# Context jobs moved in between the long jobs of the last block; lead reordered

### Which function is being tuned?

```python
shift, scale, gate = jnp.split(jax.nn.silu(c) @ w_ada[l] + b_ada[l], 3, axis=-1)
shift_c, scale_c, gate_c = jnp.split(jax.nn.silu(c_ctx) @ w_ada[l] + b_ada[l], 3, axis=-1)
h = rmsnorm(x, norm_w[l]) * (1.0 + scale[:, None]) + shift[:, None]
hc = rmsnorm(xc, norm_w[l]) * (1.0 + scale_c) + shift_c
p = h @ w_in[l]
pc = hc @ w_in[l, :, :HG_COLS]
qc, vc, kcf, gcf, kcb, gcb = hgrn_prep(pc, lb_f, lb_b)     # f = lb + (1 - lb) * sigmoid(z); k = 1 - f; g = log f
oc, s_f, s_b = bidir_scan(qc, kcf, kcb, vc, gcf, gcb, s0, s0)   # S_t = diag(f_t) S_{t-1} + k_t v_t^T
q, v, kf, gf, kb, gb = hgrn_prep(p[..., :HG_COLS], lb_f, lb_b)
o, _, _ = bidir_scan(q, kf, kb, v, gf, gb, s_f, s_b)
y = jnp.concatenate([hgrn_out(o, ...), conv_branch(p[..., HG_COLS:], conv_w[l])], axis=-1) @ w_out[l]
x = rmsnorm(x + gate[:, None] * y, final_norm_w)
```

### What was edited?

The list of jobs is interleaved: behind the long job of head h of the last pre block stand the two context jobs of head h - 1. The context block's norm, its load and the load of `wzb` move to earlier jobs, and counts that assumed the old order are derived from the list. In the lead, the three small loads come behind the first block's, the products of pieces 3, 5 and 6 stand ahead of the `columns` that wait for TensorE, the silu for TensorE comes behind those for the products, the first half of head 0's weights is asked for after piece 4 rather than 5, and heads 4 to 7 are asked for ahead of the carries of jobs 0 to 3 rather than behind those of jobs 1 to 4.

```diff
@@ -118,18 +118,17 @@
-        preps = [("pre", 3), ("pre", 2), ("pre", 1), ("pre", 0), ("own", 3), ("ctx", 0), ("own", 2), ("own", 1), ("own", 0)]
+        preps = [("pre", 3), ("pre", 2), ("pre", 1), ("pre", 0), ("ctx", 0), ("own", 3), ("own", 2), ("own", 1), ("own", 0)]
         NPREP = len(preps) - 1
-        tile_of = [0, 1, 0, 1, 0, None, 1, 0, 1]
+        tile_of = [0, 1, 0, 1, None, 0, 1, 0, 1]
         prep_of_pre = {b: p for p, (k, b) in enumerate(preps) if k == "pre"}
...
         P_CTX = [p for p, (k, b) in enumerate(preps) if k == "ctx"][0]
-        sq_jobs = {1: [2, 2, 2, 2, 3, 3, 3, 3], 2: [7, 7, 8, 8, 9, 9, 10, 10], 3: [12, 12, 13, 13, 14, 14, 15, 15], 4: [17, 17, 18, 18, 19, 19, 20, 20],
-                   5: [22, 22, 22, 23, 23, 23, 24, 24], 6: [26, 26, 27, 27, 28, 28, 29, 29], 7: [31, 31, 32, 32, 33, 34, 35, 36]}
+        sq_jobs = {1: [2, 2, 2, 2, 3, 3, 3, 3], 2: [7, 7, 8, 8, 9, 9, 10, 10], 3: [12, 12, 13, 13, 14, 14, 15, 15], 4: [17, 17, 17, 17, 18, 18, 18, 18],
+                   5: [20, 20, 21, 21, 22, 22, 23, 23], 6: [25, 25, 26, 27, 28, 28, 29, 30], 7: [34, 34, 35, 35, 36, 36, 37, 37]}
         rs_job = {p: sq_jobs[p][KD - 1] + 2 for p in sq_jobs}
-        ma_jobs = {1: [5, 5, 5, 5, 6, 6, 6, 6], 2: [12, 12, 13, 13, 14, 14, 15, 15], 3: [17, 17, 18, 18, 19, 19, 20, 20], 4: [22, 22, 23, 23, 24, 24, 25, 25],
-                   5: [26, 26, 27, 27, 28, 28, 29, 29], 6: [31, 31, 32, 32, 33, 33, 34, 34], 7: [38, 38, 39, 39, 40, 40, 41, 41]}
-
+        ma_jobs = {1: [5, 5, 5, 5, 6, 6, 6, 6], 2: [12, 12, 13, 13, 14, 14, 15, 15], 3: [17, 17, 18, 18, 19, 19, 20, 20], 4: [21, 21, 21, 21, 22, 22, 22, 22],
+                   5: [25, 25, 26, 27, 28, 28, 29, 30], 6: [32, 32, 33, 34, 34, 35, 36, 37], 7: [39, 40, 40, 41, 42, 43, 43, 44]}
         cx_order = [6, 7, 1, 3, 5]
@@ -155,17 +154,26 @@
-        jobs = [(h, 0, hTp[k % 2], 512, k, True) for k in range(NBP) for h in range(NH)]
-        for h in range(NH):
-            jobs += [(h, 0, hTc, T_CTX, NBP, True), (h, 1, hTc, T_CTX, NBP, False)]
+        jobs = [(h, 0, hTp[k % 2], 512, k, True) for k in range(NBP - 1) for h in range(NH)]
+        for h in range(NH + 1):
+            if h < NH:
+                jobs.append((h, 0, hTp[(NBP - 1) % 2], 512, NBP - 1, True))
+            if h > 0:
+                jobs += [(h - 1, 0, hTc, T_CTX, NBP, True), (h - 1, 1, hTc, T_CTX, NBP, False)]
         NJ = len(jobs)
         NJP = NBP * NH
+        job_at = {(h, d, k): n for n, (h, d, hT, N, k, own) in enumerate(jobs)}
+        N_CTX, N_BACK = job_at[(0, 0, NBP)], job_at[(0, 1, NBP)]
         def vidx(n):
-            return n if n < NJP else NJP + (n - NJP) // 2
+            h, d, hT, N, k, own = jobs[n]
+            return sum(jobs[i][5] for i in range(job_at[(h, 0, k)]))
         def last_job(i):
-            return i if i < NJP else NJP + 2 * (i - NJP) + 1
+            return max(n for n in range(NJ) if vidx(n) == i)
+
+        def carries(n):
+            return sum(jobs[i][4] < NBP for i in range(n + 1))
@@ -202,10 +210,6 @@
             e.dma_start(out=crow, in_=crow_d[:, :]).then_inc(S["d_cr"], 16)
-            e.dma_start(out=cv[:].rearrange("p a b -> p (a b)"), in_=cvec_d[:, :]).then_inc(S["d_c"], 16)
-            e.dma_start(out=badafm[:], in_=badafm_d[:, :]).then_inc(S["d_misc"], 16)
-            e.dma_start(out=normw[:], in_=normw_d[:, :]).then_inc(S["d_misc"], 16)
-
             def load_x(p):
@@ -228,15 +232,19 @@
             load_x(0)
+            e.dma_start(out=cv[:].rearrange("p a b -> p (a b)"), in_=cvec_d[:, :]).then_inc(S["d_c"], 16)
             for j in range(KD):
                 load_ss(j)
+                if j == 0:
+                    e.dma_start(out=badafm[:], in_=badafm_d[:, :]).then_inc(S["d_misc"], 16)
+                    e.dma_start(out=normw[:], in_=normw_d[:, :]).then_inc(S["d_misc"], 16)
             e.dma_start(out=lbl[:].rearrange("p a b c -> p (a b c)"), in_=lbl_d[:, :]).then_inc(S["d_lbl"], 16)
...
             e.wait_ge(S["d_pa5"], 16)
-            for p in [2, 3, P_CTX, 4, 6, 7, 8]:
+            for p in [2, 3, 4, 5, 6, 7, 8]:
                 load_x(p)
@@ -293,14 +301,14 @@
                     e.wait_ge(S[f"d_pa{h}"], 16)
-                if n == NJP + 1:
+                if n == N_BACK:
                     e.wait_ge(S["d_zb"], 16)
...
                         prepared(e, prep_of_pre[NBP - 1 - k], j)
-                    if n == NJP:
+                    if n == N_CTX:
                         prepared(e, P_CTX, j)
@@ -361,11 +369,11 @@
-            e.wait_ge(S["d_c"], 16)
-            e.activation(out=sc2[:], in_=cv[:], func=AF.Silu).then_inc(S["a_c"], 1)
             e.wait_ge(S["p_cb"], 1)
...
                 e.activation(out=cs[:, i // 2, (i % 2) * 512:(i % 2) * 512 + 512], in_=pb[i][:, :], func=AF.Silu).then_inc(S["a_cs"], 1)
+            e.wait_ge(S["d_c"], 16)
+            e.activation(out=sc2[:], in_=cv[:], func=AF.Silu).then_inc(S["a_c"], 1)
             for j in range(KD):
@@ -381,8 +389,8 @@
                     e.wait_ge(S["v_E"], n - 1)
-                    if n - 2 < NJP:
-                        e.wait_ge(S["g_cy"], n - 1)
+                    if jobs[n - 2][4] < NBP:
+                        e.wait_ge(S["g_cy"], carries(n - 2))
                 e.activation(out=sgp[n % 2][:, 0:N], in_=pb[n % 2][:, 0:N], func=AF.Sigmoid, scale=-1.0).then_inc(S["a_sg"], 1)
@@ -466,7 +474,7 @@
                     if 0 < k:
-                        e.wait_ge(S["g_cy"], NH * (k - 1) + h + 1)
+                        e.wait_ge(S["g_cy"], carries(job_at[(h, 0, k - 1)]))
                     e.tensor_tensor_scan(out=Ep[n % 2][:, 0:N][:, ::-1], data0=fp[n % 2][:, 514 - N:514][:, ::-1], data1=ones512[:, 0:N],
@@ -475,18 +483,23 @@
             e.wait_ge(S["v_nb"], 1)
-            product(1, 0, 0)
-            product(1, 1, 0)
-            for j in range(KD):
-                mult(0, j)
-            for j in range(KD):
-                if j in PEJ:
-                    columns(j)
-                else:
-                    if j > 1:
-                        product(j, 0, 0)
-                        product(j, 1, 0)
-                    products_done(j, 0)
+            for j in (1, None, 3, 5, 6, 7):
+                if j is None:
+                    for i in range(KD):
+                        mult(0, i)
+                    columns(0)
+                    products_done(1, 0)
+                    continue
+                product(j, 0, 0)
+                product(j, 1, 0)
+                if j == 3:
+                    columns(2)
+                    products_done(3, 0)
+                if j == 6:
+                    columns(4)
+                    products_done(5, 0)
+                    products_done(6, 0)
+            products_done(7, 0)
             e.wait_ge(S["d_lbl"], 16)
@@ -522,7 +535,7 @@
-            e.wait_ge(S["d_ss5"], 16)
+            e.wait_ge(S["d_ss4"], 16)
             e.dma_start(out=wpa[:, 0, 0].rearrange("p b c -> p (b c)"), in_=wpa_d[0, :, 0:KD * 128], max_dma_last_dim=4096).then_inc(S["d_pa0"], 16)
@@ -530,11 +543,11 @@
                 h, d, hT, N, k, own = jobs[n]
-                if n < NJP:
+                if n < 4:
+                    load_pa(4 + n)
+                if k < NBP:
                     e.wait_ge(S["v_E"], n + 1)
                     e.tensor_tensor(out=carry[:, h:h + 1], in0=Ep[n % 2][:, 0:1], in1=fp[n % 2][:, 1:2], op=ALU.mult).then_inc(S["g_cy"], 1)
-                if 1 <= n <= 4:
-                    load_pa(3 + n)
                 if n == 9:
@@ -544,10 +557,10 @@
                     e.dma_start(out=wh[1][:], in_=whd_d[1, :, :], max_dma_last_dim=4096).then_inc(S["d_wh1"], 16)
-                if n == 19:
+                if n == 22:
                     e.wait_ge(S["v_md"], 18)
                     e.dma_start(out=wc[1][:], in_=wcv_d[1, :, :], max_dma_last_dim=4096).then_inc(S["d_wc1"], 16)
-                if n == 23:
+                if n == 18:
                     e.wait_ge(S["v_md"], 14)
```

### Where does the old version spend its time?

How to read it: one execution, slowest core, us unless ns; L and a number is a source line. 1 busy time by engine, 2 the same in 40 slices (tenths; PEclk the granted TensorE clock), 3 DMA queues, 4 the chain that set the end, 5 groups by cost and what they waited for, 6 DMA issues and landing times.

```text
span 967.4 us, 21883 instructions; the slowest of 8 cores (959.9 to 967.4 us)
## 1 busy us (share of the span) xinstructions
PE 892.9 (92%) x6548; PEld 516.1 (53%) x6548; DVE 673.3 (70%) x1294; ACT 559.4 (58%) x942; POOL 327.6 (34%) x516
## 2 busy tenths in 40 slices
PE   7797989977887999999999999999999999699995
PEld 4664666756443555555555555555555555344442
DVE  1666888877556778888777777778778777445433
ACT  4265778886466566565665666656666566222231
POOL 0110100000112353544545436455354454333432
PEclk9999999998898999999999999999999999899998
DMA  8999478920310417026036044143143135725442
GB/s 246 236 189 246 60 153 174 163 66 24 96 48 8 102 29 99 18 38 89 18 43 86 18 64 63 24 72 51 23 72 51 28 56 87 153 93 163 148 139 102
DMA packets 62853, 87.99 MB, mean 91 GB/s; under 512 B 37521, under 2 KB 37521, under 8 KB 61713
## 3 DMA queue, kind: packets, MB, share of 16 engines
q1 hardware_dynamic: 47922, 57.22, 21.7%
q0 software_dynamic: 14816, 29.36, 21.5%
HBM read 99.15 MB, written 8.39 MB: 111 GB/s over the span
## 4 chain that ended last, share of the span: by engine, by line
PE 72%; DVE 7%; issue 6%; DMA 6%; ACT 6%; POOL 2%; SPq 0%; DVEq 0%; ACTq 0%; POOLq 0%
PE pb L693 40%; PE pb L820 8%; PE pb L700 5%; PE pb L321 4%; PE pb L307 4%; DMA s_wpa<-w_pa 2%; PE pb L260 2%; PE pb L730 1%; DMA s_wh<-w_ss 1%; DVE s_xt L410 1%; DMA s_hT_own<-w_out 1%; POOL s_wh L1308 1%; DVE s_Ep L470 1%; DMA s_ktF<-s_kh 1%; PE pb L248 1%
## 5 line engine op out<-in xcount | busy, mean ns | idle before, releaser
L693 PE MATMUL pb<-s_hT_own,s_wh 128*128 128x512 bf16 x1024 | 244.5, 383 | 4.4 <-ACT s_cgt L883 2.3
L693 PE MATMUL pb<-s_hT_own,s_wc 128*128 128x512 bf16 x1024 | 240.0, 383 | 7.1 <-ACT s_vh L920 4.5
L693 PEld LDWEIGHTS pb<-s_hT_own,s_wc 128*128 128x128 bf16 x1024 | 99.2, 99 | 119.3 <-issue 13.0
L693 PEld LDWEIGHTS pb<-s_hT_own,s_wh 128*128 128x128 bf16 x1024 | 98.3, 99 | 115.2 <-issue 10.8
L1257 POOL TENSOR_TENSOR s_ymixT<-s_acc,s_cgt 128x512 bf16<-128x512 f32 x32 | 40.7, 1271 | 224.0 <-DVE s_acc L1105 224.0
L820 PE MATMUL pb<-s_hT_own,s_ymixT 128*128 128x512 bf16 x384 | 90.3, 385 | 3.3 <-DMA s_hT_own<-w_out 3.3
L893 ACT ACTIVATE s_sg<-pb 128x512 f32<-128x512 f32 x64 | 38.2, 597 | 89.1 <-PE pb L693 89.1
L883 ACT ACT_TABLE_LOAD x32 | 41.1, 1283 | 69.3 <-PE pb L693 69.3
L307 PE MATMUL pb<-s_hTp,s_wpa 128*128 128x512 bf16 x256 | 63.8, 392 | 16.3 <-DMA s_wpa<-w_pa 12.7
L988 DVE SCALAR_TENSOR_TENSOR s_UF<-s_UF,s_rF,pb 128x128 f32<-128x128 f32 x120 | 41.7, 347 | 37.0 <-POOL s_SpF L1232 22.3
L1002 DVE SCALAR_TENSOR_TENSOR s_UG<-s_UG,s_rG,pb 128x128 f32<-128x128 f32 x120 | 41.5, 346 | 37.0 <-POOL s_SpG L1245 23.5
(11 more groups left out here) (177 smaller groups left out, 1677.8 us busy)
## 6 DMA issues: line engine op xcount, KB each, us to landing
s_wh<-w_hd POOLq DMA_DIRECT2D x8, 1280.0 KB, 13.0
s_xt<-x_pre SPq DMA_DIRECT2D x16, 512.0 KB, 10.4
s_wc<-w_cv POOLq DMA_DIRECT2D x8, 1024.0 KB, 11.5
s_xt<-x_own SPq DMA_DIRECT2D x16, 512.0 KB, 6.3
s_wc<-x_res SPq DMA_DIRECT2D x11, 512.0 KB, 3.6
out<-s_wc SPq DMA_DIRECT2D x11, 512.0 KB, 2.7
s_ymixT<-w_ga SPq DMA_DIRECT2D x8, 512.0 KB, 9.2
s_wpa<-w_pa POOLq DMA_DIRECT2D x7, 512.0 KB, 10.5
```

The lines of the kernel that those rows point to most:

```text
L693: mm = e.matmul(bank[:, :], lhsT=w[:, j, :], rhs=hT_own[:, b, j, :], start=(j == 0), stop=(j == KD - 1))
```

### How long did it take before?

| | us |
|---|---|
| median of 3 runs | 970.02 |
| three runs | 967.56, 970.02, 993.08 |
| profiled execution | 968.47 |
| its span on the slowest core | 967.4 |
| PE busy | 892.9 (92%) |
| VectorE busy | 673.3 (70%) |
| ScalarE busy | 559.4 (58%) |
| GpSimd busy | 327.6 (34%) |

### Did it help?

Run time stayed within half a per cent, up by 0.26%.

The changed kernel took 970.26 us, median of 20 runs, and the kernel before 967.93 us, median of the 20 runs beside them. The ratio is 1.0026 with a 95% interval of 1.0016 to 1.0035: 1.5 to 3.4 us slower. The profiled execution took 972.11 us, with spans of 961.1 to 971.1 us on the eight cores (before: 968.47 us, and 959.9 to 967.4 us). The ratio leaves out the executions in which some cores ran at a lower clock, up to 1100.15 us.

What follows compares the result with a forecast made beforehand. The prediction took TensorE to pace stage P, with some 74 us of work limiting the 89 us context stretch, and DMA-bound weights to limit the lead. It took 9 + 4 = 13 us off 970: 957 us, range 949 to 965 us.

Steps and rivals of the forecast that it cites:

- 4 us from the lead: Lead: reordered products save some 5 us, but weights bound next; lead and weights together bring about 4 us, not their sum.
- a long job between two short ones covers this ... 9 us gained: Context stretch of stage P: long jobs cover 14.2 us of waits for copied keys; 89 us become about 80 us.
- two thirds: Context stretch, 161 to 250 us: share expected of the way from 89 us to the limit of some 74 us.
- the way to the other side: Context block's load and norm come sooner, late blocks stall all engines, DMA-bound weights give nothing: no gain, 969 us.
- two to nine jobs: Context block's load and norm: how much sooner they fall, into a stretch with DMA share 0.74 and busy ScalarE.
- held untouched: Stage C: the prediction called it untouched and gave it no gain or loss in the sum.
- The limit that was forecast: Lead: DMA engines are full (share 1.02), idle only in holes; asking sooner fills holes, but the bytes stay.
- the next block's load as a competitor: Lead: the next block's load competes with weights asked for sooner; no size of its own.
- head 7's weights for the bound: Lead: next bound is head 7's load, asked for at 73.77 us, landing 12.94 us later; TensorE busy 12.75 of 20 us.

### Why was the prediction wrong?

The prediction was 957 us, 949 to 965 us: 9 us from the context jobs standing between long ones, 4 us from the lead, and no loss. They were taken off 970 us, the median of three runs; over 20 runs the kernel before took 967.9 us. The changed kernel took 970.3 us, 0.26% slower by the ratio. Below, z is a job's first product on TensorE, and stage C begins with the first product of the own half.

**The main cause of the measured outcome is that the new list of jobs costs time instead of gaining it.** With the old lead and the new list the kernel took 972.8 us against 967.4 us, 0.55% or 5.3 us slower. Most of that is one stall, at a norm that was placed a job too early. With the old list and the new lead it took 963.9 us, 0.43% faster. The two nearly cancel: 0.12% slower by their sum, 0.26% as measured, which is within the intervals.

**The step that failed: "a long job between two short ones covers this ... 9 us gained".** The stretch from job 24's z to the start of stage C was 85.3 us before and 85.5 us after. TensorE's wait for the copied keys in it, on one core, was 14.2 us and then 15.6 us. The step took an idle share for a reserve: three engines with 74, 71 and 69 us of work in 89 us seemed to leave 15 us, of which two thirds were to be had by mixing. Two comparisons show that mixing brings nothing. With the stall at the norm taken out the new list still needed 162.3 us from job 8's z to stage C, or 160.4 us with the weights of heads 4 to 7 asked for later, and the old list 160.7 us. And with the norms of three own blocks made cheap the new list needed 146.1 us and the old list 145.7 us, with a wait for the copied keys of 7.3 us and 7.2 us on one core. So half the wait goes with the norm work that VectorE and ScalarE do between the jobs. Of the half that stays, 3.5 and 3.4 us stand behind the z of the last job, where the last three outer products wait for their copies and no long job can stand between; in the kernel before it was 3.4 of the 14.2 us. That leaves some 3.8 us between the short jobs themselves. No part got smaller by what stands between them. In the runs with cheap norms TensorE's granted clock in this stretch was also higher, 0.99 to 1.00 against 0.94 to 0.95, so their shorter time is not the norm work alone.

What makes the waits between the short jobs was only argued. The outer product of job n - 3 waits for a copy of transposes that TensorE did at the end of iteration n - 1, and between the two it has just the z of job n. That is about 1.9 us for a long job and 1.04 us for a short one, and the list has 16 short ones in either order. Moving the copies ahead of the norm work in VectorE's order did not help: 971.2 us, the wait still 13.1 us, and jobs 8 to 21 got 6.8 us longer. But there VectorE had to wait for the transposes, 11.6 us from job 8 to job 21 on one core against 4.0 us, with the norm work behind them, so this does not rule out that the copies' place matters. A deeper pipeline between transposes and outer products wasn't tried.

**The step that was missing from the sum: the moved norm of the context block.** It was named as the way to the other side, "if late blocks stall all engines there", but had no price in the sum. The forecast moved it by "two to nine jobs" and its load with it. By the tables the norm moves five to seven jobs, and the load keeps its place behind that of the last pre block: on core 3 it was asked for at 84.6 us before and at 88.4 us in the changed kernel. It was not late data: the block's root came one job too early for a shared buffer. ScalarE waited 2.77 us for VectorE's last multiplications, with the next sigmoid behind it. Job 21 took 10.2 us from z to z against 4.4 us before. With the root one job later and the next block's squares moved with it, job 21 took 4.0 us, the stretch from job 8 to stage C fell from 166.0 to 162.3 us, and the kernel took 966.9 us, the same as the kernel before within the interval (a ratio of 0.9969 to 1.0010). So this stall is 3.7 us net, most of the new list's 5.3 us. Of the rest, 1.5 us stand at jobs 22 and 23, 11.1 us with the later root against 9.6 us before.

**The lead: the size came out, in part by luck.** 4 us were forecast, and the new lead alone gave 0.43%, 4.2 us. But in its trace stage C began only 2.2 us sooner. The rest lies in stage C, which the forecast held untouched and which no edit touches: in the two traces, with spans of 961.5 us and 967.4 us before, it took 707.6 us (median of the cores) against 712.3 us, at a granted clock of 0.987 against 0.981. In the changed kernel it took 709.3 us, which is why stage C began 4.4 us later there and the kernel was only 2.3 us slower. Why stage C got shorter is not shown.

The limit that was forecast is there. The last modulation value came at 43.42 us instead of 47.76, job 1 started 3.4 us sooner, and then full DMA engines (share 0.96 from 40 to 90 us on the slowest core) took back a part: job 8 started 0.6 us sooner in the changed kernel, 2.2 us sooner with the lead alone. The forecast named the next block's load as a competitor, but took head 7's weights for the bound. In the chain that ended last head 7's load stands no more, and in its place that of the next block (19.39 us), whose squares held job 4 to 68.2 us against 65.9 us. Asking for heads 4 to 7 sooner was worth nothing: with it undone the kernel took 965.97 us, against 966.89 us with it. TensorE idled 11.2 us for weights then instead of 3.9 us, and job 8 started at 89.5 us instead of 89.3 us. The median time of such a load from issue to landing was 11.1 us without the early asking and 19.8 us with it.

### What carries over to other kernels?

A pipeline's idle share need not be a reserve that mixing long and short work sets free; here it was none. First find which dependence makes each wait, and what stands between its two ends, and leave out of the sum what stands where the pipeline empties. When a piece of work with shared buffers is moved, check in each engine's own order that the last reader of the buffer does not stand an iteration behind the new writer. Where the DMA engines are full, do not count on asking sooner: here it made the loads take longer (19.8 us against 11.1 us) and left the time as it was. And when a size comes out as forecast, look whether it came in the stage that was changed: here half of it did not.

### What did the runs show that was not expected?

The cores of one execution drift apart in the lead: with the new lead job 8's z started at 86.7 to 93.7 us on the eight cores, where it had been 91.0 to 93.1 us. From there to stage C all cores took nearly the same (164.9 to 166.3 us), so the spread reaches stage C, which begins at 253.0 to 260.0 us, before at 251.6 to 253.9 us. It does not go straight to the end: stage C took 706.1 to 712.6 us by core, and the core that began it last was not the slowest. The spread is there without the early asking too (job 8 at 84.8 to 94.9 us), and what makes it is not shown. After a table load ScalarE went on at once: 1.28 us from 153.56 us, and the next function at 154.86 us.
